# Spatial products of a gating branch run inside the first gate block, and their product with u ahead of the convolution

**Profile.** One profiled execution on the slowest core, in us unless ns is written; L12 is line 12 of the kernel. 1 busy time (PEld: TensorE's weight loads), 2 busy tenths in 40 slices (PEclk: granted clock), 3 DMA queues, 4 the chain that ended last, 5 costly groups with the idle time before them and its releaser, 6 DMA issues.

```text
span 802.2 us, 13170 instructions
## 1 busy us (share of the span) xinstructions
PE 783.8 (98%) x4850; PEld 698.4 (87%) x4850; DVE 654.5 (82%) x851; ACT 511.6 (64%) x598; POOL 23.7 (3%) x37
## 2 busy tenths in 40 slices
PE   8999999999999999999899999999999999999996
PEld 8899999999887788887789999999987878888884
DVE  5867997579669898898774799658967998989896
ACT  7636546655678768786543555565478687868783
POOL 4020000000000000000001000000000000000000
PEclk9999899999989999999999999999999999999998
DMA  8866244266619998989365724526571999899991
GB/s 294 269 230 243 91 173 134 78 224 221 240 52 319 325 381 322 387 306 296 114 207 179 242 93 171 159 95 221 212 260 55 347 334 395 300 375 341 360 350 78
DMA packets 80842, 189.90 MB, mean 237 GB/s; under 512 B 12534, under 2 KB 24472, under 8 KB 80792
## 3 DMA queue, kind: packets, MB, share of 16 engines
q1 hardware_dynamic: 80792, 189.23, 66.4%
HBM read 188.15 MB, written 1.05 MB: 236 GB/s over the span
## 4 chain that ended last, share of the span: by engine, by line
PE 82%; DVE 9%; ACT 4%; issue 3%; DVEq 1%; DMA 0%; POOL 0%; ACTq 0%
PE bank L1349 24%; PE bank L1351 24%; PE bank L1350 24%; DVE w_lo L821 6%; PE bank L1652 2%; ACT w_hi L519 2%; ACT y_lo L525 1%; PE bank L1629 1%; PE bank L1770 1%; PE bank L1744 1%; DVE a_lo L1310 1%; PE bank L1506 1%; DVEq L1321 1%; DMA x<-in_x 0%; PE bank L1412 0%
## 5 line engine op out<-in xcount | busy, mean ns | idle before, releaser
L821 DVE TENSOR_TENSOR w_lo<-raw,w_hi 128x2048 fp32r<-128x2048 f32 (+1 forms) x146 | 318.3, 2199 | 67.0 <-ACT w_hi L519 66.6
L519 ACT ACTIVATE w_hi<-raw 128x2048 fp32r<-128x2048 f32 (+1 forms) x146 | 267.8, 1844 | 141.4 <-PE bank L1351 133.5
L1349 PE MATMUL bank<-a_hi,w_hi 128*128 128x256 f32 x688 | 197.1, 286 | 0.6 <-DVE a_lo L886 0.6
L1350 PE MATMUL bank<-a_hi,w_lo 128*128 128x256 f32 x688 | 195.8, 285 | 0.0
L1351 PE MATMUL bank<-a_lo,w_hi 128*128 128x256 f32 x688 | 195.7, 284 | 0.0
L1349 PE MATMUL bank<-w_hi,y_lo 128*128 128x512 f32 x432 | 171.6, 397 | 2.6 <-DVE w_lo L821 1.7
L1351 PE MATMUL bank<-w_lo,y_lo 128*128 128x512 f32 x432 | 168.6, 390 | 0.0
L1349 PEld LDWEIGHTS bank<-a_hi,w_hi 128*128 128x128 f32 x688 | 133.2, 194 | 1.8 <-issue 1.6
L1350 PEld LDWEIGHTS bank<-a_hi,w_lo 128*128 128x128 f32 x688 | 133.2, 194 | 0.1
L1351 PEld LDWEIGHTS bank<-a_lo,w_hi 128*128 128x128 f32 x688 | 133.2, 194 | 0.0
L1350 PE MATMUL bank<-w_hi,y_hi 128*128 128x512 f32 x288 | 112.4, 390 | 0.0
(11 more groups left out here) (306 smaller groups left out, 986.4 us busy)
## 6 DMA issues: line engine op xcount, KB each, us to landing
raw<-in_w_e_gate SPq DMA_DIRECT2D x63, 512.0 KB, 4.6
raw<-in_w_e_up SPq DMA_DIRECT2D x63, 512.0 KB, 6.2
raw<-in_w_gate SPq DMA_DIRECT2D x56, 512.0 KB, 4.5
mid<-in_w_e_down SPq DMA_DIRECT2D x54, 512.0 KB, 6.2
raw<-in_w_in SPq DMA_DIRECT2D x38, 512.0 KB, 6.8
raw<-in_w_e_down SPq DMA_DIRECT2D x18, 512.0 KB, 4.8
raw<-in_w_branch SPq DMA_DIRECT2D x16, 512.0 KB, 4.4
raw<-in_w_o SPq DMA_DIRECT2D x16, 512.0 KB, 4.5
```

The lines of the kernel that those rows point to most:

```text
L519: a.activation(w_hi[:, at.part(n), 0:w], raw_at(slot)[:, 0:w], ACT.Copy).then_inc(hi_done, 1)
L821: v.tensor_tensor(w_lo[:, part, 0:w], raw_at(slot)[:, 0:w], w_hi[:, part, 0:w].bitcast(F32), ALU.subtract).then_inc(split_done, 1)
L1349: mm(ps, a2[0], b2[0], start=first, stop=False, skip_group_check=shared)
L1350: mm(ps, a2[1], b2[0], start=False, stop=False, skip_group_check=shared)
```

**Old kernel.**

| | before |
|---|---|
| median of 3 runs | 799.93 us (798.53 to 800.4) |
| profiled execution, its own time | 803.92 us |
| profiled execution, span | 802.2 us |
| mean granted TensorE clock | 0.984 |
| busy: TensorE, VectorE, ScalarE | 98%, 82%, 64% |
| TensorE's longest waits for one line, in total | 5.2 us (VectorE L1310, in the experts), 2.1 us (GpSimd L452, at the start), 1.7 us (VectorE L821, the splits) |

**Reference program.**

```python
h = rmsnorm(x, g)
p = h @ w_in                                   # 1024 x 2304
# A: u, v of width 256; chunks of 128 tokens, 4 groups of 64 channels
u = gelu(u); v = layernorm(gelu(v))
z = einsum('gts,bnsgc->bntgc', tril(w_s), v) + b_s
y_a = u * z
# B: 4 query heads, 2 key heads of 64, window 128; D: a causal depthwise convolution of 31 taps
gates = sigmoid(h @ w_gate + b_gate)           # 1024 x 4096, four branches of 1024
m = sum_n gates[n] * (y[n] @ w_branch[n])
x = x + m @ w_o
x = x + moe(rmsnorm(x))
```

**Patch.** The spatial products go into gate block 0: channels 0 to 127 after two of the four tiles of its first unit, channels 128 to 255 after two of the four tiles of its second. The products themselves are the same. Their bank, 7, is then filled when the queries and keys are transposed, so the transposes of the second half go to bank 5 in place of bank 7. VectorE multiplies z by u ahead of the split of unit 15 and of the first taps; before, it did so after the split of unit 17.

```diff
+        QK_BANKS = (6, 5)
...
-                    a.activation(qk_t[:, t, :], bank[6 + t][:, 0:384], ACT.Copy).then_inc(S("qk_t_done"), 1)
+                    a.activation(qk_t[:, t, :], bank[QK_BANKS[t]][:, 0:384], ACT.Copy).then_inc(S("qk_t_done"), 1)
...
+                dve.wait_ge(S("z_done"), l + 1)
+                v.tensor_tensor(u_t[:, :], bank[7][:, :], u_t[:, :], ALU.mult).then_inc(S("ya_done"), 1)
                 lo(at, 15)
                 taps(0, 10)
...
                 lo(at, 16)
                 lo(at, 17)
 
-                dve.wait_ge(S("z_done"), l + 1)
-                v.tensor_tensor(u_t[:, :], bank[7][:, :], u_t[:, :], ALU.mult).then_inc(S("ya_done"), 1)
                 taps(10, 14)
...
+                def spatial(c):
+                    if c == 0:
+                        pe.wait_ge(S("sgw_done"), l + 1)
+                        pe.wait_ge(S("vn_done"), l + 1)
+                    for t in range(T):
+                        o = slice(SEQ * c + P * t, SEQ * c + P * t + P)
+                        mm(bank[7][:, o], sgsel[:, P * c:P * c + P], sgb[:, :], start=True, stop=False,
+                           skip_group_check=True)
+                        for j in range(2):
+                            g = 2 * c + j
+                            last = mm(bank[7][64 * j:64 * j + 64, o], v_n[:, t, 64 * g:64 * g + 64], sgw_t[:, g, :],
+                                      start=False, stop=True, skip_group_check=True)
+                    if c == CT - 1:
+                        last.then_inc(S("z_done"), 1)
+
                 def gate_unit(b, n, k0, tiles):
                     ready(at, n)
                     wp = parts(at, n, "p (c m) -> p c m", c=4)
                     for kk in range(tiles):
+                        if b == 0 and kk == 2:
+                            spatial(k0 // 4)
...
                 pe.wait_ge(S("qk_done"), l + 1)
+                pe.wait_ge(S("cols_done"), l + 1)
                 for t in range(T):
                     for i in range(NH // 2):
-                        last = tp(bank[6 + t][:, P * i:P * i + P],
+                        last = tp(bank[QK_BANKS[t]][:, P * i:P * i + P],
...
-                pe.wait_ge(S("sgw_done"), l + 1)
-                pe.wait_ge(S("cols_done"), l + 1)
...
-                pe.wait_ge(S("vn_done"), l + 1)
-                for c in range(CT):
-                    for t in range(T):
...
-                last.then_inc(S("z_done"), 1)
                 gate_block(2)
```

**Outcome.** Change in run time: +0.79%.

The changed kernel takes 805.16 us (median of 9 runs, 803.08 to 809.3), the kernel before beside it 798.8 us (9 runs, 798.43 to 800.4): a ratio of 1.0079, 95% interval 1.0066 to 1.0092. The change costs 6.4 us.

The account below looks back on a forecast made before the run. TensorE was taken to bound the kernel: -3.2 us for the clock drop plus 0.6 us for turns gave -2.6 us; as some runs may lack the drop, about 1.7 us came off 799.9 us: 798.2 us, 8 in 10 for 796.0 to 800.7 us.

Parts of the forecast that it names:

- TensorE bounds the kernel where the change acts ... neither VectorE nor ScalarE is waited for there: Behind both layers' spatial products: TensorE busy for all of 25.50 and 22.70 us, so only work on TensorE could gain.
- TensorE never waits for it: Ahead of unit 15: VectorE's moved product pays nothing, since TensorE was said never to wait for VectorE; no size given.
- VectorE's moved product ... costs nothing: Ahead of unit 15: the product, about 0.69 us, fits into VectorE's 1.34 us wait for ScalarE, at no cost.
- The turns between dense and small products: Around the two moved pieces: two turns added, one removed, about 0.3 us lost per layer, 0.6 us in all.
- The gain, a drop of the clock in layer 0 that would not come back: Behind layer 0's spatial products: drop cost 2.80 us, with slower last pairs about 3.2 us, gone with the change.
- The way to the other side that was named: Gate block 0, both layers: small pieces make the clock fall, some 803.7 us; slower by over 0.2% had chance 0.14.

**Why the prediction was wrong.**

The prediction was 798.2 us, 1.7 us faster; the measured time is 805.16 us, 6.4 us slower than the kernel before. Step by step:

- "TensorE bounds the kernel where the change acts ... neither VectorE nor ScalarE is waited for there": true of the kernel before. The step that failed is that this was carried over to the kernel after ("TensorE never waits for it", said of VectorE): that nobody waited for VectorE was read as room to spare. But it was busy for 25.42 of the 25.50 us behind layer 0's scores, and in layer 1 it finished the convolution 0.34 us before TensorE came for it: two engines in balance, with no room. The forecast had no term for a wait on VectorE; the changed kernel waits 4.3 us for it.
- "VectorE's moved product ... costs nothing": right for the product, which even helps; with it alone put back in its old place the changed kernel took 808.19 us. What was never asked is what TensorE's moved products delay. They stand ahead of the transposes of queries and keys. ScalarE copies those out before it rounds unit 15, a unit of weights, and VectorE can split that unit only then; behind that split VectorE works on, with one idle time of 0.46 us, through the taps, the softmax and the splits to the end of the convolution. So moving 3.5 us of TensorE's work forward, from a place where VectorE was busy to one where it waits, pushes that whole run back by 3.5 us. The product that left the run gives 0.6 us back, the spare time covers 0.3 us, and TensorE's own added time 0.4 us; the rest is a wait of about 2.2 us in each layer.
- This is the main cause of the measured outcome: TensorE waits 4.3 us in all for the convolution, and did not before. With 7 of the 31 taps left out the changed kernel took 798.86 us and the wait was gone; the kernel before gained nothing by the same cut (799.2 us). With the same two pieces placed behind the scores the kernel took 799.1 us, a ratio of 1.0012 to before (0.9995 to 1.0028).
- The turns between dense and small products, put at 0.6 us in all, cost 0.39 us per layer, 0.8 us: about right. With the wait that makes 2.71 us per layer, 5.4 of the 6.4 us. The last 1 us goes with the clock. At the same mean granted clock the two kernels differ by 5.0 to 5.4 us: at 0.995 the changed kernel took 803.88 us (one execution) and the kernel before 798.49 us (median of 18), at 0.993 they took 805.26 us (median of three) and 800.3 us (median of five). But 0.993 is the median of the changed kernel's nine executions, which go from 0.987 (809.3 us) to 0.997 (803.08 us), and 0.995 is that of the kernel before. With 7 taps left out, and the wait gone, the changed kernel's median is 0.995 again. The kernel with the product put back ran at half clock behind its longer waits; that the changed kernel's slower executions lose their clock at the same place was not shown.
- The gain, a drop of the clock in layer 0 that would not come back, was put at 3.2 us, of which, less the turns, 1.7 us went into the forecast: the drop is indeed absent after, but it belonged to the one execution that was profiled, which took 803.92 us at a mean granted clock of 0.984 against a median of 798.8 us. In 25 timed executions of the kernel before the mean clock was 0.992 to 0.995, so none had as much of it as the profiled one; how many had the drop in layer 0 is not shown. An execution like the profiled one is rare but can come: with 7 taps left out of the kernel before, one of ten had 0.984 and took 805.89 us. In the profiled execution of that kernel, which has the same long stretch of small products, the stretch and what follows it ran at clock 1.00; here is its layer 0:

```profile
88.28:94.20 5.92, 5.86 (x52) 4.38 (x52) 5.25 (x10) 4.65 (x6) 0.00 (x0) 1.00 0.00 0
94.20:116.97 22.77, 22.77 (x193) 22.77 (x192) 22.67 (x39) 12.33 (x25) 0.00 (x0) 1.00 0.52 176
```

- The way to the other side that was named, a clock that falls in gate block 0, gave 803.7 us, near the outcome by another mechanism; the clock was 1.00 there in the profiled execution after.

The Trainium skill, page Perfetto Trace Analysis, section Optimization Strategy, advises to look for the gaps on the busiest engine within a stretch and for what ends them. In the kernel before TensorE had no such gap ahead of the sums over the convolution (busy for 12.82 of 12.82 us in layer 1); here the search had to go on to the engine that is just in time, VectorE with 0.34 us to spare.

**What to carry to other kernels.**

When work of the bounding engine is moved forward, ask what it now stands in front of: follow the first result behind it to the engine that receives it, and compare that engine's run of work, begin to end, with the time at which the bounding engine comes back for the result. An engine that is nobody's wait may still have no time to spare; read its spare time as the distance between its last release and the use of it, and not from the list of waits, which has no line for an engine that is in time, by however little: here it had none for 0.34 us. Here the spatial products cost least where they stood, in a stretch in which VectorE was busy anyway: cut in two but left behind the scores, they cost no more than the noise (799.1 against 798.63 us); ahead of the hand-over to ScalarE and VectorE the change cost 6.4 us.

**What the runs showed of the hardware.**

The same stretch of small products was followed by half clock in one place and by full clock in others. In layer 0 of the kernel before, small products ran from 88.4 us, the granted clock was 0.65 from 93 to 94 us and 0.50 from 94 to 100 us, and the 192 dense matmuls behind them took 25.50 us at a mean of 0.89. In layer 1 of the same execution they took 22.70 us at 1.00, and in layer 0 of the same program with fewer taps 193 of them took 22.77 us at 1.00. A drop seen in one execution is therefore a weak term of a forecast. The Trainium skill, page TensorE: Matmul & The Clock Gate, section What's actually happening, says that the hardware's look at activity is not tied to the kernel's start, so that the place of a change of clock varies between runs. These rows agree that it varies (0.89 against 1.00); they do not show why.

A wait of TensorE can cost more than its length: in the kernel with the product with u put back, whose waits for the convolution were 2.73 and 2.75 us, the clock fell from 1.00 to 0.50, the 1.2 GHz level, in both layers, and the work from those sums to the next ones took 2.92 and 1.61 us more than at full clock. It need not: in the changed kernel's profiled execution the clock stayed at 1.00 over waits of 2.15 and 2.16 us. The wait for VectorE in the experts, 2.55 to 2.59 us and once a layer in all six kernels, shows both: in nine of the twelve places the clock fell to 0.50 during it or soon behind it, in three it stayed at 1.00. The same page, section HAM oscillation — how this bites in real kernels, tells of a kernel whose work starts cold after each wait for a transfer. The waits of 2.73 and 2.75 us agree; those in the experts do so in nine places of twelve.
